# An encoder block with four high-part slots and four raw slots, and four row products that end by column halves

**Profiler page.** The page is one execution under the profiler, slowest core; times in us unless marked ns, Lnnn a source line. Parts: engine busy times, 40 slices in busy tenths (PEclk is TensorE's granted clock), DMA queues, the critical chain, the costliest instruction groups (busy, mean ns, idle before and its releaser), DMA issues.

```text
span 539.1 us, 6908 instructions; the slowest of 8 cores (536.3 to 539.1 us)
## 1 busy us (share of the span) xinstructions
PE 503.3 (93%) x2673; PEld 420.6 (78%) x2673; DVE 426.9 (79%) x459; ACT 349.0 (65%) x415; POOL 92.2 (17%) x122
## 2 busy tenths in 40 slices
PE   2899999978999799999999899999999989999995
PEld 2888786667778677888977689978889868888784
DVE  1787886899979968999987977367865588988995
ACT  3885684466845538456677767645667688777773
POOL 0112031743453431535100000000000000000000
PEclk9999999989999889999999999999999999999999
DMA  8952934549242746275699961188989899799961
GB/s 202 319 179 102 297 117 117 198 138 308 100 157 78 131 181 235 78 172 219 224 291 324 332 240 74 56 259 268 319 268 278 264 346 334 260 290 342 340 237 40
DMA packets 18672, 117.47 MB, mean 218 GB/s; under 512 B 2192, under 2 KB 2640, under 8 KB 5968
## 3 DMA queue, kind: packets, MB, share of 16 engines
q1 hardware_dynamic: 18640, 117.03, 67.1%
HBM read 116.47 MB, written 0.56 MB: 217 GB/s over the span
## 4 chain that ended last, share of the span: by engine, by line
PE 69%; DVE 12%; DMA 10%; ACT 4%; issue 3%; POOL 1%; SPq 0%; DVEq 0%; ACTq 0%
PE ps L366 20%; PE ps L370 19%; PE ps L369 19%; DVE work L2065 4%; DMA late<-w_all_dram 3%; DVE ring L348 2%; DMA work<-x_all_dram 2%; PE ps L854 2%; DMA late<-mem_dram 2%; DMA work<-sums_dram 2%; ACT w_hi L342 1%; PE ps L680 1%; DMA ring<-w_all_dram 1%; PE ps L839 1%; PE ps L694 1%
## 5 line engine op out<-in xcount | busy, mean ns | idle before, releaser
L348 DVE TENSOR_TENSOR ring<-ring,w_hi 128x2048 fp32r<-128x2048 f32 x69 | 158.2, 2299 | 21.9 <-ACT w_hi L342 21.5
L342 ACT ACTIVATE w_hi<-ring 128x2048 fp32r<-128x2048 f32 x69 | 132.2, 1920 | 42.4 <-PE ps L370 33.0
L366 PE MATMUL ps<-tokens,w_hi 128*128 128x512 f32 (+2 forms) x288 | 104.8, 364 | 5.9 <-DVE ring L348 3.4
L369 PE MATMUL ps<-tokens,w_hi 128*128 128x512 f32 (+2 forms) x288 | 100.3, 348 | 0.0
L370 PE MATMUL ps<-tokens,ring 128*128 128x512 f32 (+2 forms) x272 | 96.0, 353 | 0.0
L1230 ACT ACTIVATE work<-ps 128x512 f32<-128x512 f32 (+3 forms) x88 | 47.3, 553 | 66.9 <-PE ps L370 25.2
L2065 DVE SCALAR_TENSOR_TENSOR work<-work,taps,work 128x512 f32<-128x512 f32 (+1 forms) x96 | 79.0, 824 | 5.5 <-POOL work L1853 2.8
L366 PEld LDWEIGHTS ps<-tokens,w_hi 128*128 128x128 f32 x288 | 56.3, 195 | 15.3 <-issue 8.9
L366 PE MATMUL ps<-w_hi,work 128*128 128x512 f32 x164 | 65.7, 400 | 1.8 <-DVE work L1963 1.8
L370 PE MATMUL ps<-w_hi,work 128*128 128x512 f32 x164 | 64.5, 393 | 0.0
L369 PEld LDWEIGHTS ps<-tokens,w_hi 128*128 128x128 f32 x288 | 56.3, 196 | 7.5 <-issue 1.2
(11 more groups left out here) (208 smaller groups left out, 842.3 us busy)
## 6 DMA issues: line engine op xcount, KB each, us to landing
ring<-w_all_dram SPq DMA_DIRECT2D x69, 1024.0 KB, 8.1
late<-w_all_dram SPq DMA_DIRECT2D x14, 1024.0 KB, 11.4
tokens<-w_all_dram SPq DMA_DIRECT2D x11, 1024.0 KB, 14.4
work<-sums_dram SPq DMA_DIRECT2D x8, 512.0 KB, 7.9
work<-w_all_dram SPq DMA_DIRECT2D x4, 1024.0 KB, 15.0
work<-x_all_dram SPq DMA_DIRECT2D x4, 512.0 KB, 8.8
ring<-w_all_dram SPq DMA_DIRECT2D x2, 512.0 KB, 9.9
late<-g_ssm_dram SPq DMA_DIRECT2D x1, 1024.0 KB, 9.4
```

The source lines that it names most:

```text
L342: act.activation(m.w_hi[:, u % NR_HI], m.raw[SLOT[u]], ACT.Copy).then_inc(sem["w_hi_ready"], 1)
L348: dve.tensor_tensor(m.w_lo[SLOT[u]], m.raw[SLOT[u]], m.w_hi[:, u % NR_HI].bitcast(F32), ALU.subtract).then_inc(sem["w_lo_dve"], 1)
L366: mm = pe.matmul(out, l_hi, r_hi, start=start, stop=False)
L369: pe.matmul(out, l_hi, r_lo, start=False, stop=False)
```

**Timings so far.**

- median time: 546.16 us (545.29 to 557.62, 3 runs)
- profiled execution: 540.93 us, span of the profiled core 539.1 us
- TensorE busy: 503.3 us (93%), 2673 matmuls
- VectorE busy: 426.9 us (79%)
- ScalarE busy: 349.0 us (65%)
- GpSimd busy: 92.2 us (17%)
- DMA: 117.47 MB, 218 GB/s over the span
- granted TensorE clock: 0.981 to 0.992 over the cores

**Reference program.**

```python
def trunk(x, mem, params):                       # x (1, 512, 1024), mem (1, 256, 1024), one layer
    x = x + mixer_block(x, ...)
    x = x + cross_attention(x, mem, ...)
    x = x + swiglu_ffn(x, ...)
    return rms_norm(x, norm_final)

def mixer_block(x, ...):
    u = rms_norm(x, norm_mix)
    q, k, v, z, xbc, dt_raw, gate_raw = jnp.split(u @ w_in, cuts, axis=-1)
    y_attn = windowed_gqa(q, k, v, attn_sink) @ w_br_attn
    y_ssm = ssd_branch(xbc, z, dt_raw, ...) @ w_br_ssm   # convolution, two chunked scans, gated norm
    gates = jax.nn.sigmoid(gate_raw)
    return (gates[..., :D] * y_attn + gates[..., D:] * y_ssm) @ w_out

def cross_attention(x, mem, ...):                # 4 heads of 256
    q, kv = rms_norm(x) @ w_q, rms_norm(mem) @ w_kv
    return softmax_attention(q, kv) @ w_o

def swiglu_ffn(x, norm_ffn, w_gate_up, w_down):  # hidden width 2816
    gu = rms_norm(x, norm_ffn) @ w_gate_up
    return (silu(gu[..., :2816]) * gu[..., 2816:]) @ w_down
```

**Modification.** The ring of raw slots has four slots instead of five, and there are four high slots instead of three. The last two units of `wa`, `wo`, `wq` and `wc` are no longer used one after the other: four products (both units) for the left 512 columns, then two and two for the right 512 columns. The identity and the columns of the token gain come in one transfer with the first 128 tokens; VectorE copies the identity to its place. The half of the cross query that is ready first is read on its own count. The step lists of all engines and the order of loads are rearranged throughout; the matmuls are the same in number and shape. The first of the two units is freed after its share of the right half, the second after the last product.

```diff
-NR_RAW, NR_MORE, NR_HI = 5, 4, 3
+NR_RAW, NR_MORE, NR_HI = 4, 4, 4
...
-    m.x_tm, m.sq, m.g_cols = r.take(SLOTS, D), r.take(2, D), r.take(KT)
+    m.x_front, m.sq = r.take(FRONT + SLOTS * D), r.take(2, D)
+    m.x_tm = m.x_front[:, FRONT:].rearrange("p (s d) -> p s d", s=SLOTS)
+    m.g_cols = m.x_front[:, P:FRONT]
...
     def tokens(s):
-        sp.dma_start(m.x_tm[:, s], dram["x_all"][:, s * D:(s + 1) * D]).then_inc(x_landed[s], 16)
+        c = slice(FRONT + s * D if s else 0, FRONT + (s + 1) * D)
+        sp.dma_start(m.x_front[:, c], dram["x_all"][:, c]).then_inc(x_landed[s], 16)
...
-    def load_identity():
-        sp.dma_start(m.con[:, 0:P], dram["con"][:, 0:P]).then_inc(sem["ident_landed"], 16)
...
     tokens(0)
-    load_identity()
     tokens(1)
     first_half()
     tokens(2)
-    load_token_gain()
+    load_step_weights()
     tokens(3)
+    load_taps()
+    load_constants()
     unit("x", 0, 0)
-    load_constants()
+    unit("x", 0, 1)
     load_rows()
...
+    def rows_end(u, hi, lo, bank, part):
+
+        if part == 0:
+            w.wait(pe, u + 1)
+        n = 1 if part else 0
+        for j in ((0, 1), (0,), (1,))[part]:
+            for i in range(2):
+                kt = 4 + 2 * j + i
+                mm = product(pe, ps[:, bank + n], (hi[:, kt], lo[:, kt]),
+                             w.parts(u + j, i * D + n * BANK, i * D + (n + 1) * BANK), False, j == 1 and i == 1)
+        mm.then_inc(sem["w_used" if part else "half_done"], 1)
...
-        rows_of(U["wa", i], 2 * i, m.o_hi, m.o_lo, 0, i == 0, i == 3)
+        rows_of(U["wa", i], 2 * i, m.o_hi, m.o_lo, 0, i == 0, False)
+
+    def attention_end(part):
+        if part == 0:
+            pe.wait_ge(sem["turn_lo"], TURN["o", 1] + 1)
+        rows_end(U["wa", 2], m.o_hi, m.o_lo, 0, part)
...
     attend(1, 0)
+    turn_attended(0)
     attend(1, 1)
-    turn_attended(0)
+    attention_branch(0)
     turn_attended(1)
-    attention_branch(0)
     attention_branch(1)
-    attention_branch(2)
-    attention_branch(3)
+    attention_end(0)
+    attention_end(1)
+    attention_end(2)
+    turn_merged(0)
     memory_values(0)
-    turn_merged(0)
     turn_merged(1)
...
     def read_cross_query(n):
         if n == 0:
+            act.wait_ge(sem["half_done"], 4)
+            act.wait_ge(sem["q_scale"], 1)
+        else:
             act.wait_ge(sem["w_used"], U["wq", 3] + 1)
-            act.wait_ge(sem["q_scale"], 1)
...
+    def place_identity():
+        dve.wait_ge(x_landed[0], 16)
+        dve.tensor_copy(m.con[:, 0:P], m.x_front[:, 0:P]).then_inc(sem["ident_ready"], 1)
```

More of the change, by code:

```diff
@@ L36 @@
 BANK = 512
+FRONT = P + KT
 HEADS, KVH, HD = 16, 4, 64
@@ L497, in sync_program @@
     store_sums()
+    unit("z", 1, 1)
     load_sums(0)
@@ L520, in sync_program @@
     unit("wb", 2, 1)
+    unit("v")
     load_sums(3)
-    unit("v")
     unit("gate", 0, 0)
     unit("gate", 0, 1)
+    unit("gate", 1, 0)
     unit("gate", 1, 1)
-    unit("gate", 1, 0)
     unit("gate", 2, 0)
+    load_memory_gain()
     unit("gate", 2, 1)
@@ L537, in sync_program @@
     unit("mk", 1)
+    load_resid()
+    unit("mk", 3)
     unit("wa", 0)
+    unit("wa", 2)
+    unit("wa", 3)
     unit("wa", 1)
-    unit("mk", 3)
+    unit("wo", 0)
     load_gain("g_cross", 0)
-    unit("wa", 3)
-    unit("wa", 2)
     unit("mv", 0)
     unit("wo", 1)
-    unit("wo", 0)
-    load_resid()
     unit("wo", 2)
+    unit("mv", 1)
     unit("wo", 3)
     unit("wq", 0)
-    unit("mv", 1)
     unit("wq", 1)
@@ L1154, in tensor_program @@
     out_product(1)
-    out_product(2)
-    out_product(3)
+    out_end(0)
+    out_end(1)
+    out_end(2)
     turn_cross(0)
@@ L1541, in scalar_program @@
     unit("x", 0, 1)
+    unit("q", 0, 0)
     read_tile(0, 0)
+    unit("q", 0, 1)
+    rates()
+    copy_step_rows()
     read_tile(0, 1)
-    unit("q", 0, 0)
-    unit("q", 0, 1)
     silu(0, 0)
-    copy_step_rows()
-    rates()
+    read_tile(0, 2)
+    unit("q", 1, 0)
+    magnitudes()
+    read_tile(0, 3)
     read_turned(0, 0)
[L1550 to L1553, removed]
+    silu(0, 1)
     unit("q", 1, 1)
+    read_query(0)
+    read_turned(0, 1)
     unit("bc", 0)
-    read_query(0)
-    silu(0, 1)
+    unit("z", 0, 0)
+    unit("z", 0, 1)
     read_query(1)
-    unit("z", 0, 0)
+    read_tile(0, 4)
+    unit("x", 1, 0)
     silu(0, 2)
-    read_tile(0, 4)
-    unit("z", 0, 1)
-    read_turned(0, 1)
+    read_tile(0, 5)
+    sum_decays()
+    silu(0, 3)
+    read_turned(0, 2)
     read_turned_query(0)
[L1565 to L1568, removed]
     unit("x", 1, 1)
+    read_z(0)
     read_turned(0, 3)
+    unit("bc", 1)
+    read_tile(1, 0)
+    read_turned_query(1)
     silu(0, 4)
[L1572 to L1575, removed]
     keep_own(0)
+    read_tile(1, 1)
     read_turned(0, 4)
-    read_tile(1, 0)
+    silu(0, 5)
+    silu(1, 0)
+    read_tile(1, 2)
     read_states(0, 0)
-    silu(0, 5)
     read_states(0, 1)
-    read_tile(1, 1)
+    unit("z", 1, 0)
     decay(0)
-    read_tile(1, 2)
-    unit("z", 1, 0)
-    silu(1, 0)
     read_tile(1, 3)
-    unit("z", 1, 1)
     silu(1, 1)
     read_turned(1, 0)
+    unit("z", 1, 1)
+    unit("x", 2, 0)
     read_tile(1, 4)
-    unit("x", 2, 0)
     read_turned(1, 1)
@@ L1595, in scalar_program @@
     read_tile(1, 5)
+    read_turned(1, 2)
     silu(1, 3)
-    read_turned(1, 2)
     silu(1, 4)
+    read_turned(1, 3)
     unit("wb", 0, 0)
+    y_squares(0)
     read_z(1)
-    read_turned(1, 3)
-    unit("wb", 0, 1)
+    read_turned(1, 4)
     high_y(0)
     read_tile(2, 0)
-    read_turned(1, 4)
-    decay(1)
+    unit("wb", 0, 1)
+    unit("x", 2, 1)
+    read_tile(2, 1)
+    keep_own(1)
     silu(1, 5)
-    y_squares(0)
-    unit("x", 2, 1)
-    keep_own(1)
     read_states(1, 0)
     unit("bc", 2)
+    read_states(1, 1)
+    unit("z", 2, 0)
     silu(2, 0)
-    read_states(1, 1)
-    read_tile(2, 1)
     read_tile(2, 2)
-    unit("z", 2, 0)
+    decay(1)
     unit("z", 2, 1)
     read_tile(2, 3)
+    read_turned(2, 0)
     silu(2, 1)
-    read_turned(2, 0)
+    read_tile(2, 4)
     read_turned(2, 1)
     silu(2, 2)
-    read_tile(2, 4)
+    read_tile(2, 5)
     unit("x", 3, 0)
@@ L1627, in scalar_program @@
     read_turned(2, 2)
-    read_tile(2, 5)
+    read_turned(2, 3)
+    keep_own(2)
+    silu(2, 4)
     unit("wb", 1, 0)
-    read_turned(2, 3)
-    silu(2, 4)
+    read_z(2)
+    read_tile(3, 0)
+    silu(2, 5)
+    read_turned(2, 4)
     high_y(1)
-    read_turned(2, 4)
-    y_squares(1)
-    read_z(2)
     unit("wb", 1, 1)
-    read_tile(3, 0)
+    unit("x", 3, 1)
+    read_states(2, 0)
     read_tile(3, 1)
-    unit("x", 3, 1)
+    decay(2)
     unit("bc", 3)
-    silu(2, 5)
-    keep_own(2)
-    decay(2)
+    unit("z", 3, 0)
     silu(3, 0)
-    unit("z", 3, 0)
-    read_states(2, 0)
     read_states(2, 1)
     read_tile(3, 2)
+    silu(3, 1)
+    y_squares(1)
     read_turned(3, 0)
+    read_turned(3, 1)
     read_tile(3, 3)
-    silu(3, 1)
     silu(3, 2)
@@ L1654, in scalar_program @@
     read_tile(3, 4)
-    read_turned(3, 1)
     unit("k")
-    silu(3, 3)
-    read_turned(3, 2)
-    silu(3, 4)
     read_tile(3, 5)
     unit("wb", 2, 0)
+    silu(3, 3)
+    high_y(2)
+    read_turned(3, 2)
     read_turned(3, 3)
-    read_turned(3, 4)
-    read_z(3)
-    high_y(2)
-    read_key(0)
-    unit("wb", 2, 1)
-    unit("v")
+    read_z(3)
+    unit("wb", 2, 1)
+    silu(3, 4)
+    unit("v")
+    read_key(0)
+    read_turned(3, 4)
+    read_key(1)
+    silu(3, 5)
     read_states(3, 0)
-    silu(3, 5)
-    read_key(1)
-    keep_own(3)
-    y_squares(2)
     unit("gate", 0, 0)
     unit("gate", 0, 1)
+    y_squares(2)
     decay(3)
     read_value(0)
-    read_value(1)
     unit("gate", 1, 0)
@@ L1681, in scalar_program @@
     unit("gate", 1, 1)
+    read_value(1)
+    read_gate(0)
+    keep_own(3)
     unit("gate", 2, 0)
     unit("gate", 2, 1)
-    read_gate(0)
     read_gate(1)
     unit("gate", 3, 0)
+    unit("gate", 3, 1)
     y_squares(3)
-    unit("gate", 3, 1)
+    high_y(3)
     unit("wb", 3, 0)
-    high_y(3)
     branch_root()
@@ L1706, in scalar_program @@
     exponents(0, 0)
-    unit("mk", 3)
+    read_keys(1)
     read_probs(0, 0)
     read_probs(0, 1)
-    read_keys(1)
     exponents(0, 1)
+    unit("mk", 3)
     read_probs(0, 2)
+    read_probs(0, 3)
     unit("wa", 0)
-    read_probs(0, 3)
+    unit("wa", 1)
+    read_probs(0, 4)
+    read_probs(0, 5)
     read_keys(2)
-    read_probs(0, 4)
-    unit("wa", 1)
-    read_probs(0, 5)
     exponents(1, 0)
@@ L1724, in scalar_program @@
     read_probs(1, 3)
+    unit("wa", 2)
     read_probs(1, 4)
     read_probs(1, 5)
+    high_turned("o", 0)
+    unit("wa", 3)
     read_keys(3)
-    unit("wa", 2)
-    high_turned("o", 0)
     high_turned("o", 1)
-    unit("wa", 3)
     unit("mv", 0)
@@ L1735, in scalar_program @@
     high_turned("merged", 0)
+    unit("wo", 2)
     high_turned("merged", 1)
-    read_values(0)
-    unit("wo", 2)
     unit("wo", 3)
@@ L1741, in scalar_program @@
```

(110 more changed lines are left out.)

351 lines of the change are left out of this document (176 added, 175 removed).

**Outcome.** New time over old: 1.0186, so slower.

The changed kernel takes 559.84 us by median (554.1 to 568.5, 4 runs), the kernel before 545.72 us (544.58 to 557.62, 4 runs). The ratio of the two is 1.0186, with a 95% interval of 1.0158 to 1.0214: slower by 1.9%, about 10 us.

A forecast was written before the change was run, and what follows sets the result against it. TensorE was taken to bound the kernel, busy for 93% of the span. Gains of 7 us (2 low parts, 2 silu, 2 paired ends, 1 head) against 4 us lost made -3 us: 546.2 becomes 543 us, range 535 to 551 us.

The forecast's parts named there:

- The step that failed first: Convolution stage: a fourth high slot and new orders shorten TensorE's waits for low parts and one silu, 2 us gained from each.
- The step that was mis-placed: Gate units and last third of feed-forward: one raw slot less leaves 1 MB not loaded ahead; 4 us lost of 6.4 us.
- The other half of that forecast: Last third, feed-forward: it lives on units loaded ahead; 1 MB less loaded ahead is 3.2 us at 332 GB/s.
- The paired ends: Last two units paired by column halves in four places: about 1.3 us more cover each, 2 us gained of 3.4.
- The head: Start of kernel, 9.6 us wait for scaled tokens: without separate identity load and small gain load, 1 us gained.
- The strongest way to the other side: Missing raw slot starves gate and feed-forward stages in full: 6.4 us lost against 2 us gained, 550.5 us; no own chance.

**Why the prediction was wrong.**

**The time and its sign.** Forecast were 543 us, 3 us faster, and a range of 535 to 551 us. The two runs that enter the ratio took 554.1 and 555.3 us, the median of all four was 559.84 us, and the kernel was 1.9% slower than before.

**The main cause** is the new lists: they ask for weights ahead of urgent work, and release a load late, so that in the mixer and at the start of the feed-forward stage the engines wait for landings, with one raw slot less to hide it. On the slowest core 10.2 us were lost by the first turned probabilities (331.0 instead of 320.8 us; 6.3 us by the mean of the cores), and at the start of the feed-forward stage, from the cross-attended product to the first hidden values, 2.1 us more (3.5 us on another core: 33.2 instead of 29.7 us). Three moved entries in the lists of ScalarE and VectorE (one z unit behind the decay work, the high part of one gate-up unit behind the turned tokens, the mask product ahead of a convolution step) brought the ratio from 1.0186 to 1.0068, with loads and slots untouched. All three go back towards the order of the kernel before. The first turned probabilities of the slowest core came at 325.8 us, and the feed-forward interval was 28.5 to 28.6 us on every core. So of the mixer's 10.2 us on the slowest core these entries are 5.2 (4.9 of the 6.3 us by the mean). The old slots, five raw and three high, gave 3.0 us on top of the moves, by the mean of four cores and from one profile each. With the lists left as changed they gave 2.1 us on the slowest core and 4.2 us by the mean, so the two shares overlap, and in these profiles the slots matter more for the mean than for the slowest core, which sets the time. About 2 us are not placed.

**The step that failed first: what the new orders do.** The prediction counted them as gain only: a fourth high slot lets ScalarE split one unit further ahead and saves 2 us for low parts, and the new orders save 2 us of a 4.1 us wait for a silu in the convolution. It put the cost of the new orders in the mixer at nothing. The runs showed the reverse: TensorE's wait for low parts went from 3.4 to 3.1 us, its waits in the convolution rose from 4.1 to 5.1 us, and a new one of 4.7 us came for the silu of z. An engine that works through its list in order stops for a unit that has not landed, and all entries behind it stop too. ScalarE's waits for a free high slot fell from 44.5 to 12.9 us, and its waits for ring landings rose from 9.4 to 49.7 us. Near 140 us it stood 7.0 us for a branch unit with the read of z behind it. The Trainium skill says the same of the engines ("PSUM — Partial Sum Buffer", Engine vs sequencer instructions): the queues of ScalarE, VectorE and GpSimd are strictly first in, first out. The trace agrees: the silu started 0.5 us after the branch unit's high part was done. It is not the fourth high slot that does this: with five raw and three high slots and the same lists TensorE waited 5.1 us at the same place. Nor is it this entry's place, which was the same in the kernel before. The unit was late because the load ahead of it was released late.

**The step that was mis-placed: where a raw slot is missed.** The prediction priced it as bandwidth, 3.2 us for each 1 MB not loaded ahead, where the DMA engines are saturated, in the gate units and late in the feed-forward stage. At 480 to 500 us TensorE stayed fully busy. The loss came where the queue of loads stood still: the load of running sums waited for the mask product until 127.3 us (113.1 us before), the weights behind it were not even issued, and the DMA engines moved nothing for 16 us, from 112 to 128 us (11 us before). Then everything was asked for at once, and they were 96% busy from 132 to 143.5 us, while TensorE waited. Four raw and four high slots in the kernel before, with its lists unchanged, cost 46 us (590.5 instead of 544.85 us), many times the price of 1 MB. In these runs the price of a slot is what the schedule leaves uncovered, not its bytes. The other half of that forecast, the feed-forward stage, holds in kind at most: ScalarE waited 4.4 us for a landing at its start, and the gate-up unit moved behind the turned tokens took that loss away with four raw slots still in place.

**The clock was left out of the sum.** In the 60 us after 100 us TensorE's idleness rose by 3.9 us, from 5.9 to 9.8 us. It worked 10.2 us at a granted clock of 0.50 instead of 2.8 us (6.0 us of them behind waits of 2.3 and 2.8 us in the convolution, 4.2 us behind the wait of 4.7 us), which by estimate loses 5.1 us instead of 1.4. By this estimate the clock nearly doubled what the longer waits cost.

**The paired ends were sized about right.** They were forecast at 2 us for four places. The stretch from the first attention product to the cross scores is 0.7 us shorter on six of the eight cores (75.5 or 75.6 instead of 76.2 us), 0.1 us shorter on the slowest one (76.1 us) and 0.3 us longer on another, and the one from the cross-attended product 1.1 to 1.2 us shorter once the gate-up unit was moved (28.5 instead of 29.7 us). Other orders changed in these stretches too, and no run has the paired ends alone, so the 1.2 to 1.9 us are a sum of both.

**The head gave nothing.** 1 us was forecast from folding identity and gain into the first transfer. The first tokens are turned from 7.4 to 10.4 us after the start, mean 8.8, where it had been 7.2 to 9.9 us, mean 8.0. By about 40 us, when the step sizes are turned, both kernels stand at 40.0 us by the mean, so nothing was lost here either.

**The strongest way to the other side** named the missing slot and 550.5 us; its direction was right and its places were not. It also treated the eight cores as one. The slowest core sets the time, and the cores' ends, 2.8 us apart in the profile before and 5.2 to 8.8 us in other runs of that kernel, lay 14.0 and 16.7 us apart with the change. The fastest core was no slower for it (535.6 us, where the fastest of the kernel before took 533.1 to 536.3 us): the loss is on the cores whose transfers come late.

**What to carry to other kernels.**

When an engine's list mixes preparation of streamed data with small urgent work, place each preparing entry behind the urgent work that can run before its data lands. In a queue of loads, look for the one that waits for a computation: what releases it sets the issue of all weights behind it, so that computation belongs early in its engine's list. Judge a change in slots by the spread of the cores and by what stands behind an entry that waits for a landing. Neither the mean DMA share nor the total of such waits shows it: the share was 45% over a stretch with 16 us of nothing in it, and the total was 35.0 us on a core that lost no time.

**What was not expected of the hardware.**

Neighbouring cores do not get their transfers alike. The unit that core 2 issued at 92.14 us was used at 107.18 us, 15.0 us later, while ScalarE waited for it; core 1 issued its own at 89.30 us and used it at 98.95 us, 9.7 us later. In the four pairs of the profiled run the two ends lie 5.5 to 15.6 us apart, and which core of a pair is late changes from run to run. In the kernel before the ends of a pair lay up to 1.8 us apart in the profile and up to 7.8 us in other runs. The Trainium skill ("HBM Reference", Specifications (TRN2)) says that the two cores of a pair share the bandwidth of one HBM domain; that fits a spread within pairs, but no run here had one core of a pair at rest, so the cause of the spread stays open.

A wait costs more than its length: 4 us at a granted clock of 0.50 behind 4.7 us of idleness, 2 us on top.
